# Sparse layer: turning the last chunks to rows, the gates' bias and the sigmoid in another order

## What was changed

The turns of chunks 17 and 18 stand ahead of the gates' product in TensorE's stream, the turn of chunk 19 behind it, and chunk 18 takes slot 2 in place of 3. VectorE reads the last chunk's rows after the first weight sum of the compression; its bias of the gates and the clearing of `kcz` stand in step 2 of the compression, and ScalarE's sigmoid in step 19 ("pb" of r = 0). TensorE's turn of the gates stands between the first two turns of cached rows. The last two columns of `xt_raw` are written once the gates' product is full, without the wait for each other.

```diff
--- before.py
+++ after.py
@@ -547,14 +547,17 @@
                     yield "sw", n - 2
                 if 0 <= n - 1 < len(chunks) and is_roped[n - 1]:
                     yield "nm", n - 1
-                if n >= len(chunks) and n < len(chunks) + 2:
-                    yield ("gt", "gates")[n - len(chunks)], 0
-                if 0 <= n - 3 < len(chunks) and chunks[n - 3][0] == "kv":
+                if 0 <= n - 3 < len(chunks) - 3 and chunks[n - 3][0] == "kv":
                     yield "tok", n - 3
+            yield "tok", len(chunks) - 3
+            yield "tok", len(chunks) - 2
+            yield "gt", 0
+            yield "tok", len(chunks) - 1
+            yield "gates", 0
 
         product(("ms", 2), 2)
         for what, n in steps():
-            product((what, n), {"z": n % 2, "nm": 2, "sw": 3, "tok": 3, "gt": 0, "gates": 1}[what])
+            product((what, n), {"z": n % 2, "nm": 2, "sw": 3, "tok": 2 if n == len(chunks) - 2 else 3, "gt": 0, "gates": 1}[what])
 
 
 
@@ -581,10 +584,14 @@
                 if 0 <= part_of < 8:
                     yield "wa", kv, part_of
                 yield "x", r, sp
+                if i == 0:
+                    yield "ga", 0, 0
                 if 0 <= part_of < 8:
                     yield "wb", kv, part_of
                 if i:
                     yield "xs", (i - 1) // 8, (i - 1) % 8
+                if i == 2:
+                    yield "gb", 0, 0
                 if i >= 2:
                     yield "ma", (i - 2) // 8, (i - 2) % 8
                 if (r, sp) in ((2, 3), (6, 1)):
@@ -1605,14 +1612,14 @@
             nc.scalar.activation(halves(z4[0:48, 0, :]), tok(ps)[0:48, :, :], ACT.Copy).then_inc(z_ready, 1)
             act.wait_ge(z_ready, len(chunks) + 1)
             act.sem_inc(fr, 1)
-            act.wait_ge(gate_biased, 1)
-            nc.scalar.activation(gates[:, 0:TT, :], gates[:, 0:TT, :], ACT.Sigmoid)
-            nc.scalar.activation(gates[0:NS, TT, :], gates[0:NS, TT, :], ACT.Sigmoid).then_inc(gates_ready, 1)
-
             for what, r, sp in compression_steps():
                 kv, g = r // 5, r % 5
                 rows_turned = (8 if g < 4 else 2) * HH
-                if what == "wa":
+                if what == "pb" and r == 0:
+                    act.wait_ge(gate_biased, 1)
+                    nc.scalar.activation(gates[:, 0:TT, :], gates[:, 0:TT, :], ACT.Sigmoid)
+                    nc.scalar.activation(gates[0:NS, TT, :], gates[0:NS, TT, :], ACT.Sigmoid).then_inc(gates_ready, 1)
+                elif what == "wa":
                     of = r
                     if sp == 0:
                         act.wait_ge(w1_in, 16 * (of + 2))
@@ -2340,6 +2347,15 @@
                     dst = nk[:, {4: 0, 5: 1, 8: 2, 9: 3}[j], :]
                 nc.vector.tensor_tensor(dst, sq4[:, n % 4, :], z4[:, n % 4, :], ALU.add).then_inc(roped, 1)
 
+            def rows_from(n):
+
+                j = chunks[n][1]
+                ps, fr = await_product(dve, ("tok", n))
+                nc.vector.tensor_copy(kvt[:, 0:TT, 128 * j:128 * j + 128], ps[:, 0, :].rearrange("p (t n) -> p t n", t=TT))
+                nc.vector.tensor_copy(kvt[0:NS, TT, 128 * j:128 * j + 128], ps[0:NS, 1, 0:128]).then_inc(kvt_ready, 1)
+                dve.wait_ge(kvt_ready, kv_turned[j])
+                dve.sem_inc(fr, 1)
+
             k = 0
             for what, n in steps():
                 kind, j = chunks[n]
@@ -2358,24 +2374,13 @@
 
                     if n + 1 == len(chunks) or not is_roped[n + 1]:
                         add_rotated(n)
-                elif what == "tok":
-                    ps, fr = await_product(dve, ("tok", n))
-                    nc.vector.tensor_copy(kvt[:, 0:TT, 128 * j:128 * j + 128], ps[:, 0, :].rearrange("p (t n) -> p t n", t=TT))
-                    nc.vector.tensor_copy(kvt[0:NS, TT, 128 * j:128 * j + 128], ps[0:NS, 1, 0:128]).then_inc(kvt_ready, 1)
-                    dve.wait_ge(kvt_ready, kv_turned[j])
-                    dve.sem_inc(fr, 1)
-            ps, fr = await_product(dve, ("gates", 0))
-            link(nc.vector.tensor_tensor(gates[:, 0:TT, :], ps[:, 0, 0:TT * 48].rearrange("p (t n) -> p t n", n=48),
-                                         P("gate_b").unsqueeze(1).to_broadcast([128, TT, 48]), ALU.add))
-            link(nc.vector.tensor_tensor(gates[0:NS, TT, :], ps[0:NS, 0, TT * 48:5 * 48], P("gate_b")[0:NS, :], ALU.add))
-            dve.sem_inc(fr, 1)
-            dve.sem_inc(gate_biased, 1)
+                elif what == "tok" and n < len(chunks) - 1:
+                    rows_from(n)
 
             dve.wait_ge(bf_ready, 3)
+            dve.wait_ge(full[0], where(("gt", 0))[1] + 1)
             for x in xt_raw:
-                link(nc.vector.tensor_copy(x[:, 766:768], cols("zerosb", 0, 2)))
-            dve.wait_ge(cmp_out, CMP_OUT)
-            link(nc.vector.memset(kcz, 0.0))
+                nc.vector.tensor_copy(x[:, 766:768], cols("zerosb", 0, 2))
             for what, r, sp in compression_steps():
                 kv, g = r // 5, r % 5
                 nb = NB if g < 4 else NBP
@@ -2390,6 +2395,18 @@
                     dve.wait_ge(w1_in, 16 * (r + 2))
                     nc.vector.tensor_tensor(ws_raw[sp % 2], w1[:, sp, :], w1[:, sp + 8, :], ALU.add)\
                         .then_inc(w1_sum_rest_ready, 1)
+                    if r == 0 and sp == 0:
+                        rows_from(len(chunks) - 1)
+                elif what == "gb":
+                    ps, fr = await_product(dve, ("gates", 0))
+                    link(nc.vector.tensor_tensor(gates[:, 0:TT, :], ps[:, 0, 0:TT * 48].rearrange("p (t n) -> p t n", n=48),
+                                                 P("gate_b").unsqueeze(1).to_broadcast([128, TT, 48]), ALU.add))
+                    link(nc.vector.tensor_tensor(gates[0:NS, TT, :], ps[0:NS, 0, TT * 48:5 * 48], P("gate_b")[0:NS, :],
+                                                 ALU.add))
+                    dve.sem_inc(fr, 1)
+                    dve.sem_inc(gate_biased, 1)
+                    dve.wait_ge(cmp_out, CMP_OUT)
+                    link(nc.vector.memset(kcz, 0.0))
                 elif what == "wb":
                     dve.wait_ge(w1_high_ready, 16 * r + 2 * sp + 1)
                     nc.vector.tensor_tensor(w1_part[1][:, sp::8, :], w1[:, sp::8, :],
@@ -2996,15 +3013,7 @@
                     pe.wait_ge(pw_rest_ready, len(chunks) + 1)
                     ps, fu = claim(pe, ("gt", 0))
                     split_products(ps, [w[:, :, 0:48] for w in pw_part[0]], u_part).then_inc(fu, 1)
-                elif what == "gates":
-                    pe.wait_ge(z_ready, len(chunks) + 1)
-                    ps, fu = claim(pe, ("gates", 0))
-                    for t in range(5):
-                        rows = 128 if t < TT else NS
-                        last = nc.tensor.transpose(ps[0:rows, 0, 48 * t:48 * t + 48], z4[0:48, 0, 128 * t:128 * t + rows],
-                                                   ident[0:48, 0:48])
-                    last.then_inc(fu, 1)
-                else:
+                elif what == "tok":
                     if is_roped[n]:
                         pe.wait_ge(roped, turned[n] + 1)
                     pe.wait_ge(z_ready, n + 1)
@@ -3019,7 +3028,15 @@
                 nr, nb, seqs = (128, NB, 2) if g < 4 else (NP // CS, NBP, 1)
                 hr = nr // seqs
                 w = seqs * nb
-                if what == "pb":
+                if what == "ga":
+                    pe.wait_ge(z_ready, len(chunks) + 1)
+                    ps, fu = claim(pe, ("gates", 0))
+                    for t in range(5):
+                        rows = 128 if t < TT else NS
+                        last = nc.tensor.transpose(ps[0:rows, 0, 48 * t:48 * t + 48], z4[0:48, 0, 128 * t:128 * t + rows],
+                                                   ident[0:48, 0:48])
+                    last.then_inc(fu, 1)
+                elif what == "pb":
 
                     pe.wait_ge(pe_sum_ready, r + 1)
                     ps, fu = claim(pe, ("pb", r))
```

## The computation

```python
def nsa_project(h, pos, w_in, b_gate, g_q, g_k):
    z = h @ w_in
    q = z[..., :NSA_QD].reshape(B, T, NSA_HEADS, HEAD_DIM)
    kv = z[..., NSA_QD:NSA_QD + 6 * NSA_KVD].reshape(B, T, 6, NSA_KV_HEADS, HEAD_DIM)
    gates = jax.nn.sigmoid((z[..., NSA_QD + 6 * NSA_KVD:] + b_gate).astype(jnp.float32))
    ...

def nsa_compress(x, pe, w1, b1, w2):
    ...
    first = jnp.einsum('bnskd,sdh->bnkh', halves + pe[:CMP_STRIDE, None, :], w1[:CMP_STRIDE])
    second = jnp.einsum('bnskd,sdh->bnkh', halves + pe[CMP_STRIDE:, None, :], w1[CMP_STRIDE:])
    hid = jax.nn.gelu(first[:, :-1] + second[:, 1:] + b1)
    return hid @ w2
```

## Baseline

| What | Value |
|---|---|
| Time, median of 3 runs | 1783.82 us (1783.65 to 1783.92) |
| The profiled execution's own time | 1782.98 us |
| Its span | 1781.0 us |
| Mean granted TensorE clock | 0.973 |
| Busy share: TensorE, VectorE, ScalarE, GpSimd | 93%, 62%, 46%, 25% |
| 849.60 to 861.50 us: TensorE, VectorE, ScalarE busy | 4.15, 9.29, 5.56 of 11.90 us |
| 861.50 to 882.00 us: TensorE, VectorE, ScalarE busy | 18.51, 18.60, 11.60 of 20.50 us |
| 882.00 to 910.00 us: TensorE, VectorE, ScalarE busy | 26.31, 25.24, 12.11 of 28.00 us |

### Profiler output for the unedited kernel

The page is one execution under the profiler, slowest core; times in us unless marked ns, Lnnn a source line. Parts: engine busy times, 40 slices in busy tenths (PEclk is TensorE's granted clock), DMA queues, the critical chain, the costliest instruction groups (busy, mean ns, idle before and its releaser), DMA issues.

```text
span 1781.0 us, 33636 instructions
## 1 busy us (share of the span) xinstructions
PE 1648.9 (93%) x13711; PEld 1524.1 (86%) x13711; DVE 1105.0 (62%) x1646; ACT 820.7 (46%) x1370; POOL 443.4 (25%) x368
## 2 busy tenths in 40 slices
PE   7999779999999998999798897898988999999997
PEld 6989648999999996999787796676755999999997
DVE  6061477777676765575776865677423776757673
ACT  4253454444443542232455543677753452626261
POOL 4344244000000003444222221697812100000000
PEclk9999989999999999999999998799998999999999
DMA  4212142231313131411332110001294322223121
GB/s 181 81 62 95 51 148 99 95 120 71 142 48 141 47 141 71 151 72 48 119 107 95 49 60 1 1 2 70 84 372 186 112 79 95 98 93 111 77 95 48
DMA packets 26149, 170.15 MB, mean 96 GB/s; under 512 B 2154, under 2 KB 13978, under 8 KB 16234
## 3 DMA queue, kind: packets, MB, share of 16 engines
q1 hardware_dynamic: 23434, 133.31, 20.1%
q0 software_dynamic: 2592, 35.13, 5.2%
HBM read 156.26 MB, written 12.17 MB: 95 GB/s over the span
## 4 chain that ended last, share of the span: by engine, by line
PE 75%; DVE 11%; ACT 9%; issue 3%; DMA 0%; ACTq 0%; DVEq 0%; SPq 0%; POOL 0%; PEldq 0%
PE slot L2939 19%; PE slot L2700 17%; PE slot L2868 15%; PE slot L3056 3%; PE slot L2891 3%; PE slot L2669 2%; PE slot L3064 2%; PE slot L3150 2%; ACT phase L1730 1%; PE slot L3165 1%; PE slot L3138 1%; PE slot L3034 1%; ACT phase L1744 1%; DVE xt_rest L2423 1%; PE slot L2744 1%
## 5 line engine op out<-in xcount | busy, mean ns | idle before, releaser
L2868 PE MATMUL slot<-h_high,w_high 128*128 128x260 f32 x784 | 222.0, 283 | 1.7 <-DVE normed_x L2231 1.7
L2868 PE MATMUL slot<-h_high,w_rest 128*128 128x260 f32 x784 | 221.5, 283 | 0.0
L2868 PE MATMUL slot<-h_rest,w_high 128*128 128x260 f32 x784 | 221.3, 282 | 0.0
L2939 PE MATMUL slot<-u_high,w_high 128*128 128x260 f32 x1024 | 206.6, 283 | 0.0
L2939 PE MATMUL slot<-u_rest,w_high 128*128 128x260 f32 x1024 | 205.7, 282 | 0.0
L2939 PE MATMUL slot<-u_high,w_rest 128*128 128x260 f32 x1024 | 205.4, 282 | 0.0
L2939 PEld LDWEIGHTS slot<-u_high,w_rest 128*128 128x128 f32 x1024 | 157.8, 188 | 0.0
L2939 PEld LDWEIGHTS slot<-u_high,w_high 128*128 128x128 f32 x1024 | 157.4, 188 | 0.5
L2939 PEld LDWEIGHTS slot<-u_rest,w_high 128*128 128x128 f32 x1024 | 157.5, 188 | 0.0
L1040 POOL TENSOR_TENSOR pw_rest<-weights,pw_high 128x1024 fp32r<-128x1024 f32 x18 | 43.4, 2409 | 442.7 <-ACT pw_high L1360 426.2
L1098 POOL TENSOR_SCALAR phase<-phase 128x128 f32<-128x128 f32 (+3 forms) x128 | 140.9, 1119 | 41.9 <-DVE phase L1840 41.6
(11 more groups left out here) (467 smaller groups left out, 4510.5 us busy)
## 6 DMA issues: line engine op xcount, KB each, us to landing
weights<-in_wt SPq DMA_DIRECT2D x47, 2048.0 KB, 7.8
weights<-in_state SPq DMA_DIRECT2D x2, 2048.0 KB, 8.1
out<-weights SPq DMA_DIRECT2D x2, 2048.0 KB, 8.3
weights<-in_w SPq DMA_DIRECT2D x2, 2048.0 KB, 8.3
out<-phase SPq DMA_DIRECT2D x6, 512.0 KB
x_rows<-residual SPq DMA_DIRECT2D x1, 2080.0 KB, 8.3
residual<-x_rows SPq DMA_DIRECT2D x1, 2080.0 KB, 10.8
phase<-in_x_prompt SPq DMA_DIRECT2D x2, 1024.0 KB, 6.7
```

What stands on the lines that cost most here:

```text
L2868: last = mm(bank, weights[w][:, KH * half + k, :], h_part[m][:, of_h, k, :], start=start and k == 0 and w == 0 and m == 0, stop=k == KH - ...
L2939: last = mm(ps[:, a, 0:HT], w[:, k, :], m[:, k, HT * a:HT * a + HT], start=k == 0 and w is high and m is x_high, stop=k == DC - 1 and w is ...
```

## Measured

The kernel needs nearly the same time, 0.15% more.

The changed kernel took 1785.71 us as the median of 21 executions (1779.73 to 1787.01), the kernel before, run beside it, 1782.16 us as the median of 21 (1780.60 to 1784.27). The ratio is 1.0015 with a 95% interval of 1.0008 to 1.0022: slower by 0.15%, which is 2.7 us.

The account below looks back on a forecast made before the run. TensorE was taken to wait for VectorE's chain between the gates' block and the compression's first products. 3.8 us gained minus 0.8, plus up to 0.5, gave 3.0 to 3.5 us: 1780.6 us, 8 times in 10 between 1778.8 and 1782.8.

Parts of the forecast that it names:

- The added wait ahead of the gates' block: Ahead of the gates' block: second turn waits for VectorE, 1.12 us idle; the block ends about 2.4 us later, near 851.5.
- VectorE's chain, 3.8 us gained: Between the gates' block and second weight sum: 3.3 us of VectorE work left, sum starting near 854.8 instead of 858.6 us.
- the two rests of the weights: VectorE's rests between the gates' block's end and the second weight sum, counted at 0.95 us.
- the first weight sum: VectorE's first sum between the gates' block's end and the second weight sum, counted at 0.4 us.
- The buffer ends: VectorE's work on buffer ends between the gates' block's end and the second weight sum, counted at 0.3 us.
- The clock over the gap at 855 us: Between gates' block and first compression products: TensorE might keep full clock over the shorter gap, up to 0.5 us more gained.
- The bias and the clearing in step 2: VectorE's 1.1 us comes back at the compression's third step, mostly hidden by 1.73 us of idle just behind it.
- The sigmoid, 0.8 us given back: Ahead of first gelu: ScalarE's 1.28 us load and 0.6 us work against 1.13 us idle; about 0.8 us lost.
- The sum: Whole forecast: 3.8 us minus 0.8, plus up to 0.5 from the clock, giving 3.0 to 3.5 us gained.

## Review

### Why the prediction was wrong

**The main cause of the measured outcome.** The changed kernel is slower than the one before (1785.71 against 1782.16 us in medians; by the ratio, 1.0015, it is 2.7 us) because TensorE's clock falls from 2.4 to 1.2 GHz near 1285 and again near 1295 us, 400 us behind the changed code. There a block of 32 matmul instructions takes 3.58 us instead of 1.92, and 16 transposes 3.45 instead of 1.94; with what waits for them the kernel goes from 0.43 us ahead to 2.85 us behind. The falls come from where the thin work at the attention's end lies in time, counted from the clock's rise near 1124.8 us, and not from the new order. Five products left out of the kernel *before* near 1267 us, 0.44 us of work there, brought both falls into its trace, and it was slower with less work (1784.26 against 1782.00 us in medians, ratio 1.0010 with an interval of 0.9997 to 1.0023; a mean clock of 0.970 or less in five of ten executions against one of 19). Two filler products of zeros, about 0.43 us, put into the *changed* kernel near 1262 us took the first fall away and brought it to within 0.7 us of the kernel before (1782.74 against 1782.00 us). Two filler products ahead of the changed code, near 829 us, did as much (1782.48 against 1782.40 us), so it is not the amount of work just ahead of the fall. In ten traces the fall came near 1285 us in the three in which the eight transposes ahead of it began 159.16 to 159.25 us behind that rise, and in none of the seven with 159.40 us or more.

**What the prediction left out.** Its sum ended where the changed code ends. It took the lead gained there as a gain of the whole program, and saw the clock only as something that could add up to 0.5 us in the gap at 855 us. No term of it held a fall elsewhere, and its range ended at 1782.8 us. This is the step that failed: the two falls cost 3.3 us, more than was left of the lead.

**The added wait ahead of the gates' block: right.** It was put at 2.4 us, with 1.12 us of idle between the first two turns. The block ended at 851.35 us instead of 849.08, 2.3 us later, and the idle was 1.12 us again.

**VectorE's chain, 3.8 us gained: mis-sized.** VectorE was to reach the second weight sum of the compression at 854.8 us and reached it at 856.12, a gain of 2.4 us. From one start to the next, the two rests of the weights took 1.65 us where 0.95 was counted and the first weight sum 0.75 where 0.4 was: each ran beside a GpSimd copy that had not overlapped it before. The prices came from a stretch where GpSimd did not copy and were used in one where it did. The buffer ends took 0.57 us where 0.3 was counted; in all it was 4.7 us where 3.3 were. Behind the sum 0.8 us more went the same way, as the sum took 0.82 us instead of 0.42 and the rest of the turned rows 1.36 us instead of 0.95, both beside a copy.

**The clock over the gap at 855 us: wrong way round.** The prediction held that a shorter gap might keep full clock. It fell 3.5 us earlier (855.1 instead of 858.6 us) and rose at almost the same time (865.3 against 865.5). The first products came 1.6 us earlier at half clock, and 1.14 us of lead was left when full clock was back.

**The bias and the clearing in step 2: as forecast, hidden.** The lead was 1.14 us at the third split of turned rows and 1.14 or 1.15 us in each step up to 18. VectorE's idle there shrank from 1.73 to 1.08 us.

**The sigmoid, 0.8 us given back: right.** It cost 0.70 us: VectorE's lead over the kernel before fell from 1.15 to 0.45 us at step 19 of the compression, behind a second table load of 1.28 us on ScalarE. With the sigmoid moved to step 9 and nothing else, the lead was 1.72 us in step 18 and 1.71 us in step 19 (0.73 us of it from ahead of the changed place).

**The sum.** The local gain at the compression's end was 0.38 us, 0.14 us of it from ahead of the changed place, where 3.0 to 3.5 were forecast, and the clock's falls cost 3.3 us on top. Without the falls the kernel would have come to about 1781.8 us, an estimate from 1782.16 and 0.4 us; that lies within the stated range, but it would have been luck, as the local gain was about an eighth of the forecast one.

**What stays open.** That position in time decides is shown at 1285 us, with three traces that have the fall against seven that do not; the times alone are close to the noise. Which later falls a given shift brings is not: filler in step 56 of the compression took the fall at 1285 us away but had falls at 1239 and 1294 us in its trace and gave back 1.5 us only, and the kernel before with 0.36 us less work at 1045 us showed no fall, since a slow stretch of the clock between took the shift up. Nor is it shown why four of 31 executions of the changed kernel escaped (1777.4 to 1779.8 us).

### What to carry to other kernels

When a change moves code by some tenths of a microsecond, compare the granted clock over the whole span before and after: stretches far behind the change in which TensorE is idle for a third of the time (here 1.8 of 5 us) can fall to half clock and cost more than the change brings. To tell such a loss from a real one, shift the same kernel by a filler of a few tenths of a microsecond in a busy stretch just ahead; a kernel that gets faster by more work has lost time to its position. And price an operation from rows in which the same neighbours run, GpSimd's copies above all.

### What the runs showed of the hardware that was not expected

- TensorE was not idle for long ahead of the fall: in the 5 us up to 1285 us it was busy for 3.23 us in the changed kernel and 3.22 us in the kernel before, with one gap of 1.77 and one of 1.78 us, and the clock fell in one and not in the other. The distance to the rise of the clock near 1124.8 us differed, by 0.29 us.
- The moment of a rise or fall differs between executions even where the program is the same so far: the clock rose at 1122.5 to 1125.1 us in ten traces, and the first slow stretch lasted from 56.4 to 63.2 us in the changed kernel and from 57.6 to 61.0 in the same kernel with filler far behind it. The Trainium skill ("TensorE: Matmul & The Clock Gate", Part 1) says that one kernel can show different numbers of slow products from run to run; the traces agree.
- Earlier work can lead to a longer slow stretch: with four products left out near 833 us the clock was low for 13.6 us from 851.6 us, against 6.8 us in the kernel before, and it rose at 865.2 and 865.5 us.
- A VectorE sum of two 128x256 tiles took 0.42 us alone and 0.83 us beside a GpSimd copy.
